# Delta rule: v is turned back to tokens by VectorE in four portions, and the additions of the projection stand behind the masks

### What does this kernel compute?

```python
def gdn_branch(x, w_in, conv_w, a_log, dt_bias, norm_g):
    h = x @ w_in
    qkv = causal_conv_silu(h[..., :CONV_CH], conv_w).astype(jnp.float32)
    ...
    v = qkv[..., 2 * QK_WIDTH:].reshape(B, S, N_GDN_V_HEADS, GDN_V_HEAD_DIM)
    ...
    o = gated_delta_rule(q, k, v, g, beta)

def gated_delta_rule(q, k, v, g, beta):
    ...
    lower = jnp.where(strict, jnp.einsum('bhnid,bhnjd->bhnij', k_beta, kc) * decay, 0.0)
    a_mat = lower + jnp.eye(CHUNK, dtype=jnp.float32)
    u = lax.linalg.triangular_solve(a_mat, v_beta, left_side=True, lower=True, unit_diagonal=True)
    w = lax.linalg.triangular_solve(a_mat, k_beta * jnp.exp(g_cum)[..., None], left_side=True, lower=True, unit_diagonal=True)
    ...
```

### Which lines change?

TensorE's eight transposes of v (steps 24 and 26) are gone. VectorE turns v instead, in four portions of 32 x 32 squares from sq to the same PSUM banks: behind the mask and behind the subtraction of level 8, and the same at level 16. A pair of additions of the projection stands now between a level's mask and its subtraction, where it stood behind the subtraction. ScalarE copies v at steps 31 and 32 instead of 27 and 29.

```diff
--- before.py
+++ after.py
@@ -727,13 +727,6 @@
                 pe.wait_ge(wide_taken, 2 * (W_GDN + 3 * g + 2))
                 turn_natural("gdn", ("va", "vb"), g, n1)
 
-            def gdn_v_back(g, t):
-                pe.wait_ge(s["silu_done"], 3 * g + 3)
-                dst, done = take("gdn", ("va2", "vb2")[t], g)
-                for k in range(4):
-                    tr = pe.transpose(dst[:, k * P:(k + 1) * P], sq[:, k * SEQ + t * P:k * SEQ + (t + 1) * P], ident)
-                tr.then_inc(done, 1)
-
             def per_head(step, g, lhs, rhs):
                 dst, done = take("gdn", step, g)
                 for hh in range(4):
@@ -876,8 +869,6 @@
                     gdn_level_p(g, 3 + (q - 23) // 2)
                 if q in (24, 26, 28, 30):
                     gdn_level_n(g, 3 + (q - 24) // 2)
-                if q in (24, 26):
-                    gdn_v_back(g, (q - 24) // 2)
                 if q in range(33, 38):
                     gdn_run(g, q - 33)
 
@@ -1423,8 +1414,8 @@
                         b, c = fill("gdn", step, g)
                         act.wait_ge(emptied[b], c)
                     act.activation(sq[:, :], sq[:, :], ACT.Silu).then_inc(s["silu_done"], 1)
-                if n in (27, 29):
-                    t = (n - 27) // 2
+                if n in (31, 32):
+                    t = n - 31
                     act.wait_ge(s["values_scaled"], g + 1)
                     b, done = full("gdn", ("va2", "vb2")[t], g)
                     for hh in range(4):
@@ -1837,6 +1828,23 @@
                         turn_rows(dst, src, i, (3,), slice(0, 2)).then_inc(filled[a], 1)
                         turn_rows(dst, src, i, (3,), slice(2, 4)).then_inc(filled[b], 1)
 
+            def turn_v(g, i):
+
+                (a, na), (b, nb) = fill("gdn", "va2", g), fill("gdn", "vb2", g)
+                if i == 0:
+                    dve.wait_ge(s["silu_done"], 3 * g + 3)
+                    dve.wait_ge(emptied[a], na - 1)
+                    dve.wait_ge(emptied[b], nb - 1)
+
+                def square(j, tiles):
+                    return dve.transpose(squares(banks[a // 2], "t b")[32 * j:32 * (j + 1), :, tiles, 32 * i:32 * (i + 1)],
+                                         squares(sq, "b t")[32 * i:32 * (i + 1), :, tiles, 32 * j:32 * (j + 1)])
+                for j in range(4 if i < 3 else 3):
+                    square(j, slice(0, TT))
+                if i == 3:
+                    square(3, slice(0, 1)).then_inc(filled[a], 1)
+                    square(3, slice(1, 2)).then_inc(filled[b], 1)
+
             def add(m, j, pair, dst, tiles=range(TT), early=0):
 
                 for t in tiles:
@@ -2052,9 +2060,13 @@
                 gdn_base(g)
                 for n in range(3, 7):
                     gdn_level_p(g, n)
-                    gdn_level_n(g, n)
                     if n >= 4:
                         adds(n - 4)
+                    if n < 5:
+                        turn_v(g, 2 * n - 6)
+                    gdn_level_n(g, n)
+                    if n < 5:
+                        turn_v(g, 2 * n - 5)
                 adds(3)
                 copied("gdn", "vn0", g)
                 b, _ = full("gdn", "vn0", g)
```

### Where does the old version spend its time?

One profiled execution on the slowest core, in us unless ns is written; L12 is line 12 of the kernel. 1 busy time (PEld: TensorE's weight loads), 2 busy tenths in 40 slices (PEclk: granted clock), 3 DMA queues, 4 the chain that ended last, 5 costly groups with the idle time before them and its releaser, 6 DMA issues.

```text
span 2814.2 us, 38959 instructions
## 1 busy us (share of the span) xinstructions
PE 2763.7 (98%) x12871; PEld 2299.8 (82%) x12871; DVE 1290.9 (46%) x2601; ACT 1377.8 (49%) x1837; POOL 2354.1 (84%) x1831
## 2 busy tenths in 40 slices
PE   9999999999999899999999999999999999999998
PEld 7888888888878788888888887888878888888886
DVE  5232234323672554755756465748354233233234
ACT  4444444444444565665654545555445444444444
POOL 8988889888888677776877787888879999999997
PEclk9999999999999999999999999999999999999999
DMA  8555555555565444544545455444555565565554
GB/s 288 192 183 183 190 190 190 188 182 176 173 221 183 135 159 149 171 158 150 174 149 164 151 178 188 157 153 144 193 180 179 188 200 187 188 200 188 197 190 132
DMA packets 284353, 502.67 MB, mean 179 GB/s; under 512 B 18021, under 2 KB 68662, under 8 KB 283190
## 3 DMA queue, kind: packets, MB, share of 16 engines
q1 hardware_dynamic: 275606, 482.55, 52.5%
q10 hardware_dynamic: 8608, 18.24, 1.8%
HBM read 498.61 MB, written 2.12 MB: 178 GB/s over the span
## 4 chain that ended last, share of the span: by engine, by line
POOL 54%; PE 24%; issue 21%; POOLq 1%; DVE 0%; DVEq 0%; ACT 0%
POOL wlo L439 54%; PE acc L495 8%; PE acc L496 8%; PE acc L497 8%; POOLq L437 0%; POOLq L434 0%; DVE x_sb L2400 0%; DVE big L2376 0%; POOLq L439 0%; DVE kv L1848 0%; DVEq L165 0%; ACT small L1464 0%; DVE small L2367 0%; POOL eps_sb L433 0%; POOL ones L431 0%
## 5 line engine op out<-in xcount | busy, mean ns | idle before, releaser
L439 POOL TENSOR_TENSOR wlo<-raw,whi 128x512 fp32r<-128x512 f32 x1824 | 2353.6, 1323 | 443.0 <-ACT whi L1066 427.4
L1066 ACT ACTIVATE whi<-raw 128x1024 fp32r<-128x1024 f32 x910 | 958.3, 1060 | 1044.4 <-PE acc L497 1002.3
L495 PE MATMUL acc<-whi,a_lo 128*128 128x512 f32 x2528 | 1001.5, 396 | 8.8 <-DVE x_sb L1848 4.8
L497 PE MATMUL acc<-whi,a_hi 128*128 128x512 f32 x2528 | 986.3, 390 | 0.0
L496 PE MATMUL acc<-wlo,a_hi 128*128 128x512 f32 x2528 | 985.7, 390 | 0.0
L495 PEld LDWEIGHTS acc<-whi,a_lo 128*128 128x128 f32 x2528 | 476.1, 188 | 110.9 <-issue 11.0
L497 PEld LDWEIGHTS acc<-whi,a_hi 128*128 128x128 f32 x2528 | 475.4, 188 | 100.8
L496 PEld LDWEIGHTS acc<-wlo,a_hi 128*128 128x128 f32 x2528 | 476.1, 188 | 96.9 <-issue 1.4
L495 PE MATMUL acc<-whi,b_lo 128*128 128x512 f32 x928 | 365.7, 394 | 0.0
L497 PE MATMUL acc<-whi,b_hi 128*128 128x512 f32 x928 | 361.4, 389 | 0.0
L496 PE MATMUL acc<-wlo,b_hi 128*128 128x512 f32 x928 | 361.2, 389 | 0.0
(11 more groups left out here) (307 smaller groups left out, 2025.6 us busy)
## 6 DMA issues: line engine op xcount, KB each, us to landing
raw<-in_w_in_ret SPq DMA_DIRECT2D x176, 512.0 KB, 4.4
raw<-in_w_in_gdn SPq DMA_DIRECT2D x176, 512.0 KB, 4.4
raw<-in_w_out SPq DMA_DIRECT2D x160, 512.0 KB, 4.5
raw<-in_w_mlp_in SPq DMA_DIRECT2D x128, 512.0 KB, 4.2
raw<-in_w_mlp_out SPq DMA_DIRECT2D x128, 512.0 KB, 4.5
raw<-in_w_in SPq DMA_DIRECT2D x80, 512.0 KB, 4.6
raw<-in_w_mem_kv SPq DMA_DIRECT2D x63, 512.0 KB, 4.8
cb<-log_decays ACTq DMA_DIRECT2D x6, 512.0 KB, 4.2
```

Of the source, the lines that this page charges most:

```text
L439: part = pool.tensor_tensor(wlo[q % 4][:, c], raw_half[:, c], whi[q % 4][:, c].bitcast(f32), ALU.subtract)
L495: pe.matmul(dst, l, w_h, start=start and block == 0, stop=False)
L497: mm = pe.matmul(dst, h, w_h, start=False, stop=stop and block == KB - 1)
L1066: act.activation(whi[q % 4][:, :], raw[j][:, (q % 2) * HALF:(q % 2 + 1) * HALF], ACT.Copy).then_inc(hi_ready, 1)
```

### How fast was the old version?

| what | before |
|---|---|
| median of 3 runs | 2816.14 us |
| the profiled execution, its span | 2815.98 us, 2814.2 us |
| granted TensorE clock | 0.996 |
| busy over the span: PE, POOL, ACT, DVE | 98%, 84%, 49%, 46% |
| busy from 960 to 1560 us: PE, POOL, DVE, ACT | 97.1%, 73.0%, 57.6%, 57.1% |
| matmuls of L495, waiting for VectorE's additions (L1848), 960 to 1560 us | 4.8 us in 4 waits, longest 1.2 us |
| ScalarE's copies of v (L1432), waiting for TensorE's transposes (L734) | 49.5 us in 12 waits, longest 10.2 us |
| transposes of L734 | 48, recorded at 273 ns each, from 973.1 to 1520.7 us |

### Did it help?

Run time stayed within half a per cent, down by 0.26%.

With the change the kernel takes 2810.03 us, the median of eleven runs (2806.10 to 2811.49); the kernel before, on the same chip, takes 2816.95 us (eleven runs, 2815.36 to 2817.78). The ratio is 0.9974, its 95% interval 0.9966 to 0.9982: 6.9 us, or a quarter of a per cent, faster. The profiled execution took 2810.22 us, with a span of 2808.4 us against 2814.2, 5.8 us less.

What follows compares the result with a forecast made beforehand. TensorE, busy 97% between 960 and 1560 us, was taken to bound the kernel where the change acts. The terms, 4.5 + 4.8 - 0.8 = 8.5 us saved, gave 2807.6 us, range 2804 to 2813.5 us.

Steps and rivals of the forecast that it cites:

- Removal of TensorE's transposes of v: In the five later groups, ten TensorE transposes at 0.45 us each go, saving 4.5 us; the first group gives nothing.
- The wait for the third pair of additions: TensorE's 1.19 us wait goes as the additions precede the last level's subtraction; four such waits sum to 4.8 us.
- VectorE's portions on the path: VectorE's 17 transposes a group, behind levels 8 and 16, cost 0.1 to 0.2 us a group, under 1 us.
- ScalarE's copies of v: In each group, the copies, later by four and three steps, wait for nothing; no time charged.
- The way to the other side: Two of four portions whole between levels: 3.7 us a group against 1.9 saved, 2825 us; chance of slower 0.06.

Runs made afterwards that it cites:

- the second profile: The whole change with only the last two of VectorE's 17 transposes of v in each group made: 2807.41 us, ratio 0.9962.
- two further profiles: The whole change run again unaltered, 2810.36 us, and the whole change with one more filling matmul (six instead of five), 2810.19 us.

### Why was the prediction near, and where its steps missed?

The forecast was 2807.6 us, 8.5 us below before, in a range of 2804 to 2813.5; measured were 2810.03 us, 6.9 us below. **The main cause of the gain is the place of the projection's additions, not the change of engine for the transposes**: with the additions alone moved between a level's mask and its subtraction, the stretch of the levels fell from 596.81 to 590.12 us, 6.7 of the 9.0 us that the whole change gave there, and that kernel took 2810.38 us.

- Removal of TensorE's transposes of v, forecast 4.5 us, 0.45 us for each of ten, none in the first group. Right: with the additions moved, the levels took 590.12 us with TensorE's transposes and 585.80 us with neither them nor most of VectorE's, 4.3 us apart. Another 0.46 us of their price is hidden by a gap at the loop's branch that was that much longer in the second profile, so that each of the ten cost 0.48 us. The first group gained nothing (34.1 us from the wait ahead of its level 8 to its run, 34.0 before). To read the cost from the distance of starts (4.09 against 3.65 us) and not from the record of 0.60 us was what made it right: ten times 0.60 us would have been 6.0.
- The wait for the third pair of additions, forecast 4.8 us. Right in mechanism, too small in size: moving them gave 6.7 us. The forecast summed idle times as recorded, four of 1.19 us. By starts each costs 1.46 us, and there was a fifth, which the trace puts down to "issue". Five would be 7.3 us; 0.6 us of one was not gained, where the loop branches back.
- VectorE's portions on the path, forecast under 1 us. This term was sized too small: without most of their transposes the levels are 2.0 us shorter. The portions themselves took what was forecast (1.86 us for four transposes against 1.85, though the 17 similar ones in 7.73 us that it was taken from give 1.82). The forecast let VectorE begin the second portion 3.18 us behind the start of TensorE's second product of level 8, by the trace of before. In the fourth of the five groups it began 3.56 us behind it (1397.65 to 1401.21), because an idle time of 0.44 us stood between the subtraction and the turning back. The trace has two such idle times, 0.9 us together, in the second and the fourth group, where the portions cost 0.63 and 0.57 us; in the others they cost 0.24 to 0.27 us. What the 0.44 us waited for is not known.
- What the forecast had no term for: the time behind the levels, where no instruction had changed. Of the 9.0 us gained 2.5 us were given back from the layer norm to the second HGRN group, 79.2 and 114.4 us instead of 78.2 and 112.8, with the same number of matmuls at a lower granted clock. Profiles of the change had 0.98 and 0.97 there, the kernel before 1.00 and 0.98. What made the clock fall is not shown. In the levels the misses in size nearly cancel, which is luck (1.9 us more from the wait, 1.2 us more lost to the portions, 0.2 us less from the transposes: 9.0 us instead of 8.5); the loss behind the levels then made the whole gain smaller than forecast.
- ScalarE's copies of v, moved three and four steps later, were forecast to wait for nothing. They waited in each of the six groups, 22.6 us in all: 18.9 us in the first, 0.6 to 0.9 us in the others. This cost nothing that the trace shows, as no instruction waited for the copies.
- The way to the other side, two portions whole on the path from level to level and 2825 us, was not what threatened. With the portions in place but the additions left behind the subtractions the kernel took 2830.99 us: the portions delay the first pair of additions, whose accumulator the third quarter of the projection needs, and TensorE waits 1.84 to 1.92 us for it in each of the five groups; in three groups the granted clock then falls and costs about 1.6 us more each. The two parts of the change are not independent: VectorE's turning of v alone loses 11.2 us in the levels and 14 us in all, with the additions moved it gains 2.35 us in the levels (2.55 and 2.72 us in two further profiles).
- Whether turning v on VectorE gains anything in the whole time, once the additions are moved, is not shown: 2810.03 and 2810.36 us with it, 2810.38 without, ratios to the kernel before of 0.9966 to 0.9982 and 0.9969 to 0.9989 against 0.9970 to 0.9988.

On which engine should transpose, the Trainium skill, "VectorE: DVE Perf Modes", section "Rules for kernel authors", advises TensorE for a 128 x 128 transpose that may end in PSUM. The durations here agree: half of a group's v took TensorE 0.45 us, a quarter of it took VectorE 1.86 us. The engine with the longer time was still the better place in the levels, since TensorE was busy 97% of that stretch and VectorE 58%.

### What carries over to other kernels?

Before work is moved to an engine with idle time, put first what others wait for: here moving a pair of additions (1.3 us) into a 2.96 us gap gave three quarters of the gain in the levels at no cost that the runs show, and was the condition for the rest. Price a wait or a short instruction by the distance of the starts around it, compared with the same pair undisturbed; the recorded idle time (1.19 us for 1.46) was a fifth too small, the recorded duration (0.60 us for 0.45) a third too large. When gains are a few microseconds, measure them between recurring points of the trace, since a clock that falls elsewhere moves the total by as much.

### What did the hardware show that was not expected?

With the additions left behind the portions, a wait of TensorE of 1.92 us (1.84 in the first group) between two busy stretches was followed by a fall of its granted clock to the lower level (matmuls of 512 columns 0.43 us apart instead of 0.23, 1.2 instead of 2.4 GHz) in three of five groups with the same instructions. Behind the waits of 1.13 to 1.19 us in the five groups of the kernel before it did not fall (granted clock 1.00 from 1080 to 1600 us). The Trainium skill, "TensorE: Matmul & The Clock Gate", section "Part 1: The HAM clock gate (the 'warmup' mystery)", says that the gate follows how busy the array has been and that where it changes varies from run to run. The trace agrees in this: the wait of 1.92 us was followed by the low clock in three groups and not in a fourth, and runs of one kernel granted 0.993 to 0.997. What it would take to keep the clock up behind the layer norm stays open; one more filling matmul, which closed an idle time of 0.89 us, did not do it.
